# A hybrid attention layer on eight cores: state of the earlier tokens from block-wise sums, queued normalisation passes, reordered attention stage

### What is the reference?

```python
def gla_mixer(q, k, v, gk, g_out, norm_w):      # 4 heads, dk 128, dv 256
    def step(state, inp):                        # chunk by chunk
        o_inter = einsum(qb * exp(bb), state)
        ...
        k_dec = kb * exp(b_last - bb)
        new_state = state * exp(b_last) + einsum('bhcd,bhce->bhde', k_dec, vb)
        return new_state, o_inter + o_intra
    ...
    o = o * rsqrt(mean(o * o) + RMS_EPS) * norm_w * silu(g_out)

def reference(x, ...):
    proj = x @ w_in                              # q,k,v,g of the GLA heads, gate, q,k,v of the window heads
    gk = log_sigmoid(gk_lo @ w_gk2 + b_gk) / 16
    gla_out = gla_mixer(q_g, k_g, v_g, gk, g_g, gla_norm_w)
    swa_out = swa_mixer(q_s, k_s, v_s, sinks)    # window of 128, 16 query heads on 2 key heads
    x = layer_norm(ALPHA * x + concat(gla_out, swa_out) @ w_out, ln1_g, ln1_b)
    hdn = square(relu(x @ w_up))                 # 2048 -> 8192
    return layer_norm(ALPHA * x + hdn @ w_down, ln2_g, ln2_b)
```

### What does the change do?

- Passes 0 and 1 are replaced by `prev_state`. It takes the earlier tokens in four blocks of 512, the last block first. For each block it turns x into rows by transposes (`x_rows`), computes gates, decays and decayed keys, and adds up the 2048 x 512 product of x and the decayed keys (`sums`). After the last block this sum is multiplied by the value weights, once per head.
- The first block of x, the gate weights and the key weights are sent in this order; own x is queued while the blocks run.
- `misc`: window keys are projected once and copied to both halves of the partitions; window values are projected feature-major and transposed; the gate projection puts four groups of 32 output columns side by side.
- The normalisation on ScalarE and the two passes on VectorE become two passes on VectorE (`centre`, `rescale`). In layer norm 1 at most one of them is queued after each unit of 16 matmuls; in layer norm 2 of pass 2 they are carried over into the projections of pass 3 (`late`); in pass 3 the last two column groups of the last slice are computed tile by tile, each followed by its normalisation.
- Silu is built from Exp, Ln, Exp and a product. The transposes of a chunk come two chunks later instead of one. The second window projection comes after the linear attention; the first four residual tiles are loaded ahead of it.

```diff
+            dma("pool", "c1", ident_b[:], ident_in, [], [ident_b[:]])
+            queue_half(xT_prev, 1, 1, 1, 1)
             issue_x(4)
             dma("pool", "c0", wgk2_b[:], w_gk2, [], [wgk2_b[:]])
-            dma("pool", "c1", ident_b[:], ident_in, [], [ident_b[:]])
+            load_piece("c7", wg_prev, w_kv[:, 4096:4608])
...
+            def prev_state():
+                wks = [load_w(w_gla[h * 3][:, 0:2048], 16, 128) for h in range(4)]
+                load_piece("c8", wkv_prev, w_kv[:, 0:4096])
+                queue_half(xT_prev, 1, 0, 1, 0)
+                queue_half(xT_prev, 0, 1, 0, 0)
+                queue_half(xT_prev, 0, 0, 0, 1)
+                issue_x(12)
...
+                blocks = [XV[1][:, :, 512:1024], XV[1][:, :, 0:512], XV[0][:, :, 0:512], XV[0][:, :, 512:1024]]
+
+                def x_rows(b, kg2):
+                    for tq in range(4):
+                        bkb = next_bank()[:, :].bitcast(BF16)
+                        for j in range(8):
+                            tr(bkb[:, j * 128:(j + 1) * 128], blocks[b][:, kg2 * 8 + j, tq * 128:(tq + 1) * 128])
+                        cp("act" if tq % 2 else "dve", x_tok[:, tq, kg2 * 1024:(kg2 + 1) * 1024], bkb)
+
+                def gates(b):
+                    bk = next_bank()
+                    for j in range(4):
+                        for i in range(4):
+                            mm(bk[32 * i:32 * (i + 1), :], wg_prev[:, 4 * i + j, :], blocks[b][:, 4 * i + j, :], j == 0, j == 3)
+                    cp("act", gkloT[:, 0:512], bk[:, :])
+
+                def decays(b):
+                    s0 = (1 - b % 2) * 4
+                    hs = slice(s0 * 128, s0 * 128 + 512)
+                    for h in range(4):
+                        bk = next_bank()
+                        mm(bk[:, :], wgk2_b[:, h * 128:(h + 1) * 128], gkloT[:, 0:512], True, True)
+                        tf = tmpf[h]
+                        act(tf, bk[:, :], AF.Exp, bias=negb[:, h:h + 1], scale=-1.0)
+                        act(tf, tf, AF.Ln, bias=1.0)
+                        P.add("dve", lambda hh, o=c_f[:, h, hs], d0=pat_f[:, :], d1=tf:
+                              hh.tensor_tensor_scan(o, d0, d1, 0.0, ALU.mult, ALU.add), [pat_f[:, :], tf],
+                              [c_f[:, h, hs]])
...
+                def keys(b):
+                    s0 = (1 - b % 2) * 4
+
+                    def rows(h):
+                        bkb = next_bank()[:, :].bitcast(BF16)
+                        for j in range(4):
+                            tr(bkb[:, j * 128:(j + 1) * 128], kd_tmp[h][:, j * 128:(j + 1) * 128])
+                        cp("dve" if h % 2 else "act", kd_all[b % 2][:, :, h * 128:(h + 1) * 128],
+                           bkb[:, 0:512].rearrange("p (t d) -> p t d", t=4))
+
+                    for h in range(4):
+                        bk = next_bank()
+                        for kc in range(16):
+                            mm(bk[:, :], wks[h][1][:, kc, :], blocks[b][:, kc, :], kc == 0, kc == 15)
+                        tf = tmpf[h]
+                        for j in range(4):
+                            act(tf[:, j * 128:(j + 1) * 128], c_f[:, h, (s0 + j) * 128:(s0 + j + 1) * 128], AF.Exp,
+                                bias=negcC[:, h, s0 + j:s0 + j + 1], scale=1.0 / 16.0)
+                        tt(kd_tmp[h], bk[:, :], tf, ALU.mult)
+                        if h:
+                            rows(h - 1)
+                    return rows
+
+                def sums(b, dcs):
+                    for dc in dcs:
+                        bk = next_bank()
+                        for t in range(4):
+                            mm(bk[:, :], x_tok[:, t, dc * 128:(dc + 1) * 128], kd_all[b % 2][:, t, :], t == 0, t == 3)
+                        mp = m_part[dc // 8][:, dc % 8, :]
+                        if b == 0:
+                            cp("act" if dc % 2 else "dve", mp, bk[:, :])
+                        else:
+                            tt(m_all[:, dc, :] if b == 3 else mp, mp, bk[:, :], ALU.add)
+
+                x_rows(0, 0)
+                gates(0)
+                x_rows(0, 1)
+                decays(0)
+                rows = keys(0)
+                bk = next_bank()
+                for kc in range(16):
+                    mm(bk[:, 0:128], wkv_prev[:, kc, 0:128], blocks[0][:, kc, 384:512], kc == 0, kc == 15)
...
+                for b in range(4):
+                    sums(b, range(0, 8))
+                    if b < 3:
+                        x_rows(b + 1, 0)
+                        gates(b + 1)
+                    sums(b, range(8, 16))
+                    if b < 3:
+                        decays(b + 1)
+                        x_rows(b + 1, 1)
+                        keys(b + 1)(3)
+                    if b == 0:
+                        for h in range(2):
+                            load_piece(f"wo{h}", wv_prev[h], w_gla[h * 3 + 1])
+                    if b == 1:
+                        queue_half(xT_own, 0, 0, 0, 0)
+                        issue_x(4)
+                    if b == 2:
+                        wcap[0] = 1 << 30
+                        for wi, _ in wks:
+                            release_w(wi)
+                        queue_half(xT_own, 0, 1, 0, 1)
+                        issue_x(4)
+                wvs = [(None, wv_prev[0]), (None, wv_prev[1])] + [load_w(w_gla[h * 3 + 1], 16, 256) for h in (2, 3)]
+                for h in range(4):
+                    bk = next_bank()
+                    for kc in range(16):
+                        mm(bk[:, 0:256], m_all[:, kc, h * 128:(h + 1) * 128], wvs[h][1][:, kc, :], kc == 0, kc == 15)
+                    cp("dve", S_f[:, h, :], bk[:, 0:256])
+                    cp("act", S_b[:, h, :], S_f[:, h, :])
+                    if h >= 2:
+                        release_w(wvs[h][0])
...
+                def gk_unit(wg1, half):
+                    hs = slice(half * 512, (half + 1) * 512)
+                    bk = next_bank()
+                    for j in range(4):
+                        for i in range(4):
+                            mm(bk[32 * i:32 * (i + 1), :], wg1[:, 4 * i + j, :], xT[:, 4 * i + j, hs], j == 0, j == 3)
+                    cp("act", gkloT[:, hs], bk[:, :])
...
+                        bv = next_bank()
+                        proj_fm(w1, 128, 128, half, bv)
+                        cp("act", vsT_h[half], bv[:, :])
...
+                        proj_fm(w1, 0, 128, half, bk)
+                        ks_copies(bk, 128 + half * 512, 512)
...
+                        bkb = next_bank()[:, :].bitcast(BF16)
+                        for j in range(4):
+                            tr(bkb[:, j * 128:(j + 1) * 128], vsT_h[half][:, j * 128:(j + 1) * 128])
+                        cp("act", vs[:, 1 + half * 4: 5 + half * 4, :], bkb[:, 0:512].rearrange("p (t e) -> p t e", t=4))
...
-                        act(tf, bk[:, :], AF.Silu)
+                        act(tf, bk[:, :], AF.Exp, scale=-1.0)
+                        act(tf, tf, AF.Ln, bias=1.0)
+                        act(tf, tf, AF.Exp, scale=-1.0)
+                        tt(tf, tf, bk[:, :], ALU.mult)
...
+                    for t in range(10):
+                        if t > 1:
+                            tpose(t - 2)
+                        if t < 8:
+                            chunk(t)
+                        yield
...
-                swa = chain(swa_blocks(0), swa_blocks(1))
-                drive(misc())
...
+                old = chain(*late)
+                late.clear()
+                drive(misc(), (old, 1.0))
                 def load_res(t):
                     dma("sp", f"z{t}", acc[t], x_own[tok0 + t * 128: tok0 + (t + 1) * 128, :], [], [acc[t]])
+
+                drive(swa_proj(0), (old, 1.0))
+                drive(old)
+                b0, b1 = swa_blocks(0), swa_blocks(1)
+                g0, g1, g2, g3 = [gla_chunks(h) for h in range(4)]
+                drive(gla_proj(0), (b0, 0.75))
+                drive(gla_proj(1), (b0, 0.4), (g0, 1.0))
+                drive(g0)
+                drive(gla_proj(2), (b0, 0.3), (g1, 1.0))
+                drive(g1)
+                drive(b0)
+                drive(gla_proj(3), (g2, 1.0))
+                drive(g2)
+                for t in range(4):
+                    load_res(t)
+                qs1 = swa_proj(1)
+                for i in range(8):
+                    advance(qs1)
+                    advance(g3)
+                    if i in (2, 4, 6):
+                        advance(g3)
+                    if i >= 4:
+                        advance(b1)
+                        advance(b1)
+                drive(qs1)
+                drive(g3)
...
-                    nm = next_small()
-                    stt(nm, mv[:, 0:1], -1.0, rs, ALU.mult, ALU.mult)
-                    act(acc[t], acc[t], AF.Identity, bias=nm, scale=rs)
-
-                def affine(t):
-                    tt(acc[t], acc[t], gbc, ALU.mult)
```

(166 more changed lines are left out.)

212 lines of the change are left out of this document (68 added, 144 removed).

### Where does the old version spend its time?

The page is one execution under the profiler, slowest core; times in us unless marked ns, Lnnn a source line. Parts: engine busy times, 40 slices in busy tenths (PEclk is TensorE's granted clock), DMA queues, the critical chain, the costliest instruction groups (busy, mean ns, idle before and its releaser), DMA issues.

```text
span 3092.7 us, 39609 instructions; the slowest of 8 cores (3079.1 to 3092.7 us)
## 1 busy us (share of the span) xinstructions
PE 2850.7 (92%) x15376; PEld 1449.9 (47%) x15376; DVE 993.8 (32%) x1472; ACT 703.9 (23%) x1349; POOL 131.6 (4%) x239
## 2 busy tenths in 40 slices
PE   3999999788999999999996999878999999999993
PEld 1766466534444444444443466534444444444441
DVE  2233444355121211211246344346221211212246
ACT  2132466323100100101104366423200100100102
POOL 1100000000000000000000000000000000000000
PEclk8999999899999999999997999989999999999997
DMA  9785543732544335444475333633434434444432
GB/s 144 106 127 71 76 69 62 142 90 62 86 77 81 70 69 86 78 71 80 82 118 148 69 69 59 126 103 55 96 69 84 80 66 84 82 69 82 75 62 109
DMA packets 52535, 265.53 MB, mean 86 GB/s; under 512 B 4848, under 2 KB 21504, under 8 KB 23168
## 3 DMA queue, kind: packets, MB, share of 16 engines
q0 software_dynamic: 46016, 220.66, 43.2%
q1 hardware_dynamic: 6336, 42.35, 3.9%
HBM read 466.85 MB, written 16.78 MB: 156 GB/s over the span
## 4 chain that ended last, share of the span: by engine, by line
PE 82%; DVE 7%; ACT 5%; DMA 3%; issue 3%; POOL 0%; DVEq 0%; ACTq 0%; SPq 0%; POOLq 0%
PE ps L283 81%; DVE racc L306 5%; ACT racc L303 2%; DMA racc<-x_own 2%; DMA xreg<-xT_prev 2%; ACT L303 1%; PE ps L286 1%; ACT small L303 1%; ACT rext L303 1%; DVE S_f L314 0%; ACT rexu L303 0%; DVE rext L306 0%; DVE rexu L314 0%; DVE racc L314 0%; POOL xreg L326 0%
## 5 line engine op out<-in xcount | busy, mean ns | idle before, releaser
L283 PE MATMUL ps<-wring,xreg 128*128 128x512 bf16 (+2 forms) x7952 | 1386.1, 336 | 1.1 <-DVE xreg L320 1.1
L283 PE MATMUL ps<-xreg,wring 128*128 128x512 bf16 (+1 forms) x5664 | 1243.5, 381 | 45.3 <-DMA wring<-w_kv 32.8
L283 PEld LDWEIGHTS ps<-wring,xreg 128*128 128x128 bf16 x7952 | 771.7, 99 | 597.9 <-issue 30.6
L283 PEld LDWEIGHTS ps<-xreg,wring 128*128 128x128 bf16 (+1 forms) x5664 | 550.1, 98 | 720.0 <-issue 78.5
L303 ACT ACTIVATE tmpr<-ps 128x512 f32<-128x512 f32 (+1 forms) x320 | 177.8, 555 | 1391.7 <-PE ps L283 1389.8
L306 DVE TENSOR_TENSOR xreg<-tmpr 128x512 bf16<-128x512 f32 x256 | 177.3, 692 | 710.8 <-ACT tmpr L303 710.8
L306 DVE TENSOR_TENSOR racc<-racc,ps 128x512 f32<-128x512 f32 x192 | 132.0, 688 | 454.6 <-PE ps L283 454.6
L314 DVE SCALAR_TENSOR_TENSOR racc<-racc,ps 128x512 f32<-128x512 f32 x128 | 87.9, 687 | 282.0 <-PE ps L283 255.9
L306 DVE TENSOR_TENSOR racc<-racc,rext 128x2048 f32<-128x2048 f32 x64 | 146.7, 2291 | 26.6 <-ACT racc L303 23.0
L286 PE MATMUL ps<-ident_b,rexu 128*128 128x128 bf16 x384 | 39.3, 240 | 101.2 <-DVE rexu L314 51.0
L303 ACT ACTIVATE small<-small 128x1 f32<-128x1 f32 x192 | 38.5, 201 | 386.2 <-DVE small L717 376.7
(11 more groups left out here) (75 smaller groups left out, 911.7 us busy)
## 6 DMA issues: line engine op xcount, KB each, us to landing
wring<-w_up POOLq DMA_DIRECT2D x64, 1024.0 KB, 9.2
wring<-w_down POOLq DMA_DIRECT2D x64, 1024.0 KB, 9.1
wring<-w_gla POOLq DMA_DIRECT2D x32, 1024.0 KB, 9.9
racc<-x_own SPq DMA_DIRECT2D x16, 1024.0 KB, 15.5
y<-racc SPq DMA_DIRECT2D x16, 1024.0 KB, 3.9
xreg<-xT_prev POOLq DMA_DIRECT2D x16, 512.0 KB, 14.5
xreg<-xT_own POOLq DMA_DIRECT2D x16, 512.0 KB, 15.7
wring<-w_qs POOLq DMA_DIRECT2D x8, 1024.0 KB, 10.6
```

The source lines that it names most:

```text
L283: P.add("pe", lambda h: h.matmul(out, lhsT=lhsT, rhs=rhs, start=start, stop=stop), [lhsT, rhs], [out])
```

### How fast was the old version?

| | before |
|---|---|
| time, median of 3 runs | 3095.33 us |
| profiled execution: its time / its span | 3094.26 us / 3092.7 us |
| TensorE (PE) busy | 2850.7 us (92%), 15376 matmuls |
| VectorE (DVE) busy | 993.8 us (32%) |
| ScalarE (ACT) busy | 703.9 us (23%), of it 52 table loads 66.7 us |
| chain that ended last | PE 82%, DVE 7%, ACT 5%, DMA 3%, issue 3% |
| read from HBM | 466.85 MB |
| granted TensorE clock, by core | 0.970 to 0.973 |

### What was expected?

TensorE was taken as the bound, busy for 2851 of 3093 us. Savings of 52 + 20 + 35 + 22 + 18 + 25 = 172 us and some 15 more gave 3095 - 187, about 2908 us, range 2850 to 2960.

### Did it help?

Faster: a run takes 8.7% less time than it did.

The changed kernel takes 2823.9 us (median of three runs, 2822.92 to 2825.30) against 3093.9 us (the three runs of the table above and a fourth): a ratio of 0.9127, 95% interval [0.9109, 0.9145]. Executions in which one half of the cores ran at a lower clock are left out of all times here. The gain of 270 us is larger than the 187 us that were forecast.

What follows compares the result with a forecast made beforehand.

Steps and rivals of the forecast that it cites:

- Earlier tokens: State of the earlier tokens: fewer matmul columns and an earlier first matmul were to save 52 us.
- The count of columns: Earlier tokens, units of 512 columns: 896 for two passes become about 664; the 232 saved are 50 us.
- take 10 us off: Earlier tokens: 10 us deducted from the columns' saving, since transposes of 128 columns may cost more than their columns.
- the start: First matmul needs half of x instead of the window weights, for which TensorE stood until 33 us: 12 us saved.
- Layer norm 1: TensorE idles 9 of 20 us in a stretch of layer norm 1; queued passes should return 35 us.
- End of pass 2: TensorE idles 31 us at the end of pass 2; carrying the normalisation over should return 22 us.
- The smaller projections: Own passes: window keys once instead of twice, gate columns side by side; 10 us a pass, 20 in all.
- The attention order and the loads: Attention stage: reordered attention and earlier residual loads were to save 25 us.
- The transposes two chunks later and the rest of the attention: Delayed transposes: some 15 us more, added after the sum of the other terms.
- The tail: End of kernel: shrinks by only 18 us, as tiles still need two passes and the last weights wait for the ring.
- The forecast's way to a slower kernel: VectorE's passes and evictions hold up TensorE's banks, blocks take 60 us, layer norm stalls stay: about 3110 us; slower 0.03.

### Why was the prediction right in direction and too small?

The forecast was 187 us of gain (2908 us, at least 2850), and 270 us came. The mechanisms were the right ones; the two largest terms were too small by 23 and 28 us, and some 16 us came where no term stood; the rest are smaller misses, nearly all to the same side.

**The main cause.** TensorE, which bounds this kernel, got fewer matmul columns and stopped standing. By stages, 75 us came from the state of the earlier tokens, 93 us from the output projections and the MLP behind them, 83 us from the attention stages (the end of pass 2, carried into pass 3, included), 20 us from the end. Two parts carry half of it: with the earlier tokens folded in by the old passes alone the kernel takes 2893.5 instead of 2823.9 us, 69.6 us more; with layer norm 1 as before alone, 2887.4 us, 63.5 us more. With the old order of the attention stage, 22 us more, the parts that were undone come to 155 of the 270 us; the rest is read from the lengths of stages in the two traces.

**Earlier tokens: 52 us forecast, 75 us measured.** The count of columns, 50 us less, was close: matmul time of the stage fell by 57 us (210.2 to 152.9 us). The step that failed was to take 10 us off because transposes of 128 columns may cost more than their columns. At the full clock they hardly do. Two rounds of 32 transposes in the trace of the changed kernel, the first at the start (granted clock 0.50, that is 1.2 GHz), the second in a later block (1.00, 2.4 GHz):

```profile
24.93 3.59 PE L295 MATMUL ps<-ident_b,xreg 128*128 128x128 bf16 x32
...
97.15 1.95 PE L295 MATMUL ps<-ident_b,xreg 128*128 128x128 bf16 x32
```

That is 0.061 us each, against 0.054 us for a quarter of a matmul of 512 columns (0.215 us); for the 320 transposes of the four blocks this comes to about 2 us, an estimate, and not to 10. The other part is the start: forecast as 12 us, taken from the one wait until 33 us. The idle time of the stage fell by 18 us (51.5 to 33.6 us): TensorE's waits for transfers fell by 25 us, from 44.1 us (32.8 for the window weights, 11.3 for the second half of x) to 19.3 us, and waits inside the blocks, most of them for VectorE's decayed keys, took 7 us back. The 23 us are thus the 10 taken off, 7 by which matmul time fell more than the count of columns, and 6 of idle time. Sending the weights ahead of x alone cost 18.5 us: the first transposes then start at 32.6 instead of 11.8 us, and nothing later is slack enough to make it up.

**Layer norm 1: 35 us forecast, 63.5 us measured.** The forecast saw the wait, 9 of 20 us in one stretch, and let queued passes return 35 us without saying how that was worked out. This term is the step that failed. TensorE's waits at the transposes of layer norm 1 in pass 2 of the kernel before (656 to 800 us: in total, times, longest):

```profile
PE ps L286 <- ACT small L303: 13.8, 5, 5.2
PE ps L286 <- ACT rexu L303: 10.6, 3, 5.1
```

That is 24.4 us, and 25.0 us in pass 3. The forecast thus left some 14 of 49 us standing and put the slower matmuls behind the waits at nothing. In the changed kernel 0.4 us of wait is left in either pass; what the 63.5 us hold beyond the waits, some 15 us, fits the lower clock behind them (an estimate). Before, the transposes of the first four tiles stood one unit of 3.4 us apart in TensorE's queue, while each tile needed a chain: statistics, a ScalarE pass of 2.10 us, two VectorE passes, a ScalarE copy of 1.91 us. Transposes of the kernel before, on TensorE's timeline:

```profile
671.51 1.86 PE L286 MATMUL ps<-ident_b,rexu 128*128 128x128 bf16 x16 [5.18 <-ACT small L303]
673.17 4.64 PE L283 MATMUL ps<-wring,xreg 128*128 128x512 bf16 x16
681.20 1.10 PE L286 MATMUL ps<-ident_b,rexu 128*128 128x128 bf16 x16 [3.38 <-ACT small L303]
```

A tile came every 9.7 us against 4.5 us of work on TensorE. After, at the same place of the layer norm:

```profile
546.63 1.05 PE L295 MATMUL ps<-ident_b,rexu 128*128 128x128 bf16 x16
547.52 7.07 PE L292 MATMUL ps<-wring,xreg 128*128 128x512 bf16 x31
554.43 1.06 PE L295 MATMUL ps<-ident_b,rexu 128*128 128x128 bf16 x16
```

The transposes now stand two units apart: a tile every 7.8 us, all of it work. The same work, eight units and the transposes of four tiles, took 49.2 us before (656.3 to 705.5 us) and takes 31.3 us (538.7 to 570.0 us). Both halves of the change count: queuing both passes at once, with the transposes one unit apart again, cost 25 us; the ScalarE pass in the chain again cost 39 us; both 63.5 us. With both back, TensorE waited 23.3 us at the transposes of pass 2, and the granted clock fell to 0.83 in those stretches. What the clock adds shows in the kernel before, where the granted clock is 0.83 between 660 and 680 us: the 16 transposes behind a wait took 1.86 instead of 1.05 us, and the unit behind them 4.64 instead of 3.62 us. The Trainium skill, "TensorE: Matmul & The Clock Gate", Part 1, has the array at 1.2 GHz after idling and at 2.4 GHz when kept busy; this trace agrees, 1.86 us behind a wait of 5.18 us and 1.05 us between matmuls for the same 16 transposes.

**End of pass 2: 22 us forecast, about 28 us measured.** The first block of pass 3 (window keys and values, gates, decays) took 64.6 us before and 24.1 us after, 40.5 us less; in pass 2, where no normalisation was waiting, the same block went from 30.3 to 18.3 us, 12 us less. The 28 us between are the normalisation's, read from these lengths; no run undoes the carry-over alone. Before, TensorE stood for it once, for 30.9 us, and ran 3.4 us longer at the lower clock behind that; after, this wait is left of it, at the last decay of the block:

```profile
1509.41 35.96 PE L292 MATMUL ps<-xreg,wring 128*128 128x512 bf16 x154 [5.22 <-ACT racc L312]
```

The normalisation work did not shrink, it moved under the projections that do not need its memory; the decays do need it.

**About right.** The smaller projections: 10 us a pass forecast, 12 us measured in pass 2 by the length of that block. The attention order and the loads: 25 us forecast, 22 us measured with the old order alone. The transposes two chunks later and the rest of the attention: 15 us forecast, about 19 us left over of the attention stages (83 less 24 for the projections, 28 for the end of pass 2 and 12 for the old order's share there). No run tests these 19 us by themselves, and the 52 table loads of ScalarE that are gone lie in the same stages, so they may be part of it; the forecast had no term for them. The tail: 18 us forecast, 19.8 us measured, and for the stated reasons: VectorE still needs 8.1 us a tile against 6.9 us of TensorE, and TensorE waited 7.1 us for the last weights.

**Open.** Of the 93 us in output projection and MLP, layer norm 1 accounts for 63.5 and the old order's share there for 13; some 16 us are not assigned. The old order was only run with the transposes two chunks later, so the two may share them. Loading the residual tiles later in the program text changed nothing (2824.3 us), but the loads then left at the same time, so late loads as such were not tested.

**The other side.** The forecast's way to a slower kernel, VectorE's passes and evictions holding up TensorE, did not occur. A block takes 37.7 us, not the 60 us of that forecast. In the fullest stretch of layer norm 1 VectorE is 96% busy and TensorE still does not wait: at most one queued pass of 2.3 us comes between the evictions of two units, the copies of finished products out of TensorE's accumulators.

### What carries over to other kernels?

Where an engine that works in order meets work that depends on a slower chain, space that work at least as far apart as the chain takes for one item, cut the chain into pieces that fit between two evictions, and take hand-overs to a third engine out of it; here that returned 63.5 us without removing VectorE work. Price a wait in full, and add the lower clock behind it. When weights and input come over the same queues, send first what the first unit needs alone, and choose a unit of work that needs little: a block of 512 tokens could start at 11.8 us where the passes of 1024 tokens, put back with all their gates first, started at 29.8 us.

### What did the runs show of the hardware?

Back-to-back transposes of 128x128 took 0.061 us each at granted clock 1.00 and 0.112 us at 0.50. The Trainium skill, "TensorE: Matmul & The Clock Gate", Part 4, says that the full clock does not engage for transposes; here the rounds of 32 that ran between matmuls kept 1.00, and those at the start of the changed kernel ran at 0.50. No run here has a long stretch of transposes alone.

Gate matmuls of 32 columns, four side by side, cost 0.060 us with 512 moving columns, where a full matmul of 512 costs 0.215 us (465 in 100 us):

```profile
200.66 1.91 PE L292 MATMUL ps<-xreg,wring 128*32 128x512 bf16 x32
```

That is 3.6 times as fast. The Trainium skill, "TensorEngine Tiling (Array Packing)", section Overview, gives up to 4 times as the theoretical speedup for a dimension of at most 32. The 3.6 times here agree with it.
